# A hybrid encoder layer on one core: the residual factor folded into the roots of the norms, and GpSimd's scaling of the tokens removed

## The chip, the core and the metric

The kernel runs on one core of one Trainium2 chip. The metric is the device time of one execution in microseconds. A core has five engines which work beside one another, each through its own queue in order: TensorE (PE in the profile), VectorE (DVE), ScalarE (ACT), GpSimd (POOL) and SyncE (SP, here only a queue of transfers). They wait for one another by semaphores alone, and the kernel writes each wait out.

## The reference

One layer on 512 tokens of width 1024. Three groups of heads make a `mix`: a pooling group (256 columns), chunked attention (384) and an S5 state space (384). Then:

```python
heads = concat(rms_norm(y_pool, g_pool), rms_norm(y_attn, g_attn), rms_norm(y_ssm, g_ssm))
h = layer_norm(DN_ALPHA * x + heads @ w_out, ln1_g, ln1_b)      # DN_ALPHA = 2 ** 0.25
combine = route(h, w_router, router_bias)                       # grouped top 2 of 16 experts
ffn = moe(h, combine, w_exp_gate, w_exp_up, w_exp_down)
ple = sigmoid(h @ w_ple_gate) * (p @ w_ple_proj)
x = layer_norm(DN_ALPHA * h + ffn + ple, ln2_g, ln2_b)
```

`rms_norm(x)` is `x / sqrt(mean(x*x) + 1e-5) * g`, `layer_norm` subtracts the mean and divides by `sqrt(var + 1e-5)`, then applies gain and bias. All is float32.

## The kernel before

The order of the work is written out by hand, one program for each engine. Its parts are, in order of time: the projections and the state space (to about 105 us), attention and gating (to 137), the weighting of values and the output projection with the first layer norm (137 to 208), the ple gate and the routing (208 to 268), sixteen experts (268 to 425), and the last sums and the second norm. Tokens are worked in four tiles of 128 (`NT = 4`).

What matters here is the passage from the heads to the first norm.

The output projection is `heads @ w_out` with the heads in `hdT` (eight pieces of 128 rows, in region_e) and the weights `w_o` (region_b, eight pieces). The rms norms aren't applied to the heads. Instead the projection is made per group (pool, state space, attention) into separate PSUM banks, and when DVE gathers the three groups it multiplies each by `rms_r`, the inverse root for that token and group (`stt` at L1765: `xh = bank * rms_r + xh`, group by group). `xh` (region_f) holds the tokens by rows; it comes by a transfer that SyncE issues at 111 us, and GpSimd multiplies it by alpha, tile by tile, in `scale_x` (L570). DVE waits for `x_scaled` before it adds to a tile.

For the roots, squares of the heads have to be summed per token and group. ScalarE writes squares of pieces of the heads: the first of a group into `ssum[group]` (region_g), the others into one of two buffers `sq2` (in region_a), each with `sq_done` + 1. GpSimd adds the others to `ssum` in `add_squares` (L566), five times, each waiting for a count of `sq_done` (2, 3, 5, 7, 8) and giving `sq_added` + 1. As there are but two buffers, ScalarE waits for `sq_added` 1, 2 and 3 before it writes the square in L812 and the ones of the second and third `pv_copy` (L761 copies the weighted values, L762 squares them). GpSimd's program in this part is in order: the pool windows, a wait for `xh_in`, four `scale_x`, five `add_squares`, an iota for a later part. PE sums the columns of `ssum` with matmuls against ones (L1192, `sum_squares`), put between the matmuls of the projection for tile 0 (L1176, `mix_part`). It waits for `sq_added` 3 before the first of them, and for `sq_added` 5 and `pv_evac` 3 before the attention group. Before that stretch PE runs `weigh_values` (L1092), three pairs of heads.

ScalarE, after its last square, copies five pieces of the heads (L822), five of `w_out` (L825) and four of w_ple_gate (L828) into a rounded upper part, and waits for `pe_sq`, the last sum of squares. Then it takes the three square roots (L835), for which it loads a table; the bias is the tile `eps_t`. DVE subtracts the upper parts to get lower parts: w_ple_gate (L1729 casts, L1716 subtracts), heads (L1733), `w_out` (L1724; two pieces after `pe_mix` 1, three after `pe_mix` 2, which PE gives as it is done with a group of tile 0, for they overwrite `w_o` in place). Then it waits for the roots, takes their reciprocal (L1744), waits for the gain and bias of the norm (`ln_in`), and gathers tile 0: L1765 three times for each half, statistics (L1770, L1771), ScalarE's root of the variance (L860, bias `eps_t`), and `normalise_rows` (L1749 to L1752), which gives `h_ready`. PE goes on with tiles 1 to 3 (L1187 for the split matmuls, L1176 for the attention group), each half waiting for `wo_read`, DVE's reading of the banks before it.

SyncE's queue in this part: `w_out` and the tokens at 110 and 111 us, w_ple_gate in three transfers (the last behind the pool group's matmuls, `pe_pm` 2), w_ple_proj and `pT` behind the gating, then (waiting for `ssm_done` 6 and `sq_done` 8) the gain and bias of the norm, then eight transfers of zeros, and, as `h_ready` comes, the rows of h. Later, the first expert weights wait for `pe_wo` 8, the others for PE's progress.

Of the kernel before, what the change touches and what calls it, by code (L numbers as in the profile page):

```python
# [19 lines left out]
ALU = mybir.AluOpType  # L20
ACT = mybir.ActivationFunctionType
AX = mybir.AxisListType

P = 128
D = 1024
T = 512
NT = T // P
KD = D // P
POOL_W, ATT_W, SSM_W = 256, 384, 384
# [10 lines left out]
ALPHA = 2.0 ** 0.25  # L40
EPS = 1e-5
# [63 lines left out]
def trunk(nc, io, out):  # L105
    with ExitStack() as ctx:
        def sb(name, shape, dt=F32):
            return ctx.enter_context(nc.sbuf_tensor(name, shape, dt))

        def sem(name):  # L110
            return ctx.enter_context(nc.semaphore(name))
# [18 lines left out]
        ln_mv = sb("ln_mv", [P, NT, 2])  # L130
        ln_rs = sb("ln_rs", [P, NT, 2])
# [3 lines left out]
        rms_r = sb("rms_r", [P, 3, NT])  # L135
# [40 lines left out]
        xh = RF[:, :].rearrange("p (t d) -> p t d", t=NT)  # L176
# [85 lines left out]
        bank = [ctx.enter_context(nc.psum_tensor(f"bank{i}", [P, 512], F32)) for i in range(8)]  # L262


        def dram(name, shape, dt=F32):
# [13 lines left out]
        r_s = rt[:, 0:NT * NE]  # L279
        r_sel = rt[:, 1024:1024 + (NT + 1) * NE].rearrange("p (t e) -> p t e", t=NT + 1)  # L280
        eps_t = sb("eps_t", [P, 1])


        io_t = sb("io_t", [P, 2 * NT], I32)
# [21 lines left out]
        S = {n: sem(n) for n in (  # L306
            "xw_hi_set xw_lo_set x_in4 wq_in wo_hi_set wo_lo_set pe_mix wpg0_in x_in0 x_in1 x_in2 x_in3 wqk_in wv_in wup_in small_in par_in rb_in gp_in wglu_in rc_in "
            "wo_in wpg_in wpp_in ln_in xh_in "
            "const_set dve_step act_step gp_step uT_done qk_done pool_in_done v_done rates_in bx_ready bxT_done "
            "kern_in kern_done rot_ready xrot_done "  # L310
            "u_out u_back m0_in s_ready s_moved y_evac y_out y_back yin_ready gelu_done glu_lo_set glu_sig ssm_done "
            "pool_ready pool_mixed pe_u pe_qk pe_pool pe_v pe_bxT pe_kern pe_x pe_s pe_pt pe_pv pe_pm pe_y "
            "pe_glu s_read s_max p_exp p_norm pt_evac pv_evac sq_done sq_added pe_sq rms_sqrt x_scaled wo_read pe_wo "
            "ang trig rt_by_token sel_ready gu_hi_set gu_lo_set z_ready ln_sqrt h_ready pe_hT hT_evac h_out0 h_out1 h_out2 h_out3 pe_rt sig_rt pe_cnt slots_ready inv_put "
            "inv_back tok_ready ye_zero ple_hi_set ple_lo_set pe_pg pe_pp ple_sig ple_done "
            "e_in0 e_in1 e_in2 e_in3 hg_in0 hg_in1 hg_in2 hg_in3 ye_out0 ye_out1 ye_out2 ye_out3 pe_hgT hgT_evac pe_gu silu_done a_ready "
# [152 lines left out]
        def _(gp):  # L469
# [8 lines left out]
            g = nc.gpsimd  # L478
# [25 lines left out]
            while m < NC:  # L504
# [11 lines left out]
                t = tmp_g[:, 0:Q * m].rearrange("p (q c) -> p q c", q=Q)  # L516
# [26 lines left out]
            a, b2 = pl_s[:, 0], pl_s[:, 1]  # L543
# [19 lines left out]
            def add_squares(i, group, r):  # L563

                gp.wait_ge(S["sq_done"], (2, 3, 5, 7, 8)[i])
                g.tensor_tensor(ssum[group], ssum[group], sq2[:, r, :], ALU.add).then_inc(S["sq_added"], 1)  # L566
                gp.wait_ge(S["sq_added"], i + 1)

            def scale_x(t):
                g.tensor_scalar(xh[:, t, :], xh[:, t, :], ALPHA, None, ALU.mult).then_inc(S["x_scaled"], 1)  # L570

            gp.wait_ge(S["xh_in"], 16)
            for t in range(NT):
                scale_x(t)
            add_squares(0, 1, 0)
            add_squares(1, 1, 1)
            add_squares(2, 0, 0)
# [73 lines left out]
        def _(ac):  # L651
            a = nc.scalar
# [100 lines left out]
            def pt_copy(h):  # L753
                for u, (_, o, w) in enumerate(PT_UNITS):
                    k = 3 * h + u
                    ac.wait_ge(S["pe_pt"], k + 1)
                    a.activation(probT[h // 2][:, h % 2, o:o + w], bank[PT_BANKS[k % 3]][:, 0:w], ACT.Copy).then_inc(S["pt_evac"], 1)
# [74 lines left out]
                gate_upper(k)  # L832
            ac.wait_ge(S["pe_sq"], 1)
            for g in range(3):
                a.activation(rms_r[:, g, :], bank[4][:, g * NT:(g + 1) * NT], ACT.Sqrt, bias=eps_t[:],  # L835
                             scale=[1.0 / POOL_W, 1.0 / SSM_W, 1.0 / ATT_W][g]).then_inc(S["rms_sqrt"], 1)
            ac.wait_ge(S["sq_added"], 5)
            gate_upper(PG_ORDER[4])

            def hT_copy(t):  # L840
                for u in range(2):
                    ac.wait_ge(S["pe_hT"], 2 * t + u + 1)
                    a.activation(hT[:, 4 * u:4 * u + 4, t * P:(t + 1) * P], bank[4 + u][:].rearrange("p (k t) -> p k t", k=4),
                                 ACT.Copy).then_inc(S["hT_evac"], 1)

            def hidden_upper(t):
                ac.wait_ge(S["hT_evac"], 2 * t + 2)
                a.activation(h_hi[t][:].rearrange("p (k t) -> p k t", k=KD), hT[:, :, t * P:(t + 1) * P], ACT.Copy).then_inc(S["ple_hi_set"], 1)
# [8 lines left out]

            for t in range(NT):
                ac.wait_ge(S["z_ready"], t + 1)
                a.activation(ln_rs[:, t, 0:1], ln_mv[:, t, 1:2], ACT.Sqrt, bias=eps_t[:]).then_inc(S["ln_sqrt"], 1)  # L860
                if t >= 1:
                    hT_copy(t - 1)
                if t == 1:
                    hidden_upper(0)
# [106 lines left out]
        def _(pe):  # L971
# [36 lines left out]
            def qk_split(n, w, w_hi, w_lo, width, parts):  # L1008

                _, m = QK_ORDER[n]  # L1010
                dst = bank[QK_BANKS[n]][:]
                for k in range(2):
                    mm(dst, w[:, k, m * P:(m + 1) * P], xT[:, k, :], start=(k == 0), stop=False)
                pe.wait_ge(S["xw_hi_set"], parts)
                for x in (ux_hi, ux_lo):
                    for k in range(6):
                        mm(dst, w_hi[:, k * width + m * P:k * width + (m + 1) * P], x[:, k * T:(k + 1) * T], start=False, stop=False)  # L1017
                pe.wait_ge(S["xw_lo_set"], parts)
                for k in range(6):
                    last = mm(dst, w_lo[:, k * ATT_W + m * P:k * ATT_W + (m + 1) * P], ux_hi[:, k * T:(k + 1) * T], start=False, stop=(k == 5))  # L1020
                last.then_inc(S["pe_qk"], 1)
# [464 lines left out]
        def _(dv):  # L1486
            v = nc.vector
# [3 lines left out]
            def link(ins):  # L1491

                n[0] += 1
                ins.then_inc(S["dve_step"], 1)
                dv.wait_ge(S["dve_step"], n[0])
# [7 lines left out]
                link(tt(o_i, o_i, t, ALU.add))  # L1503

            link(v.memset(eps_t[:], EPS))

            dv.wait_ge(S["rates_in"], 16)
            dv.wait_ge(S["act_step"], 1)
# [209 lines left out]
            def gate_lower_of(i):  # L1718
                dv.wait_ge(S["ple_hi_set"], i + 1)
                gate_lower(PG_ORDER[i])  # L1720
# [27 lines left out]
            def normalise_rows(t, signal, sqrt_signal, count):  # L1748
                link(v.reciprocal(ln_rs[:, t, 1:2], ln_rs[:, t, 0:1]))  # L1749
                link(ts(xh[:, t, :], xh[:, t, :], ln_mv[:, t, 0:1], ln_rs[:, t, 1:2], ALU.subtract, ALU.mult))  # L1750
                link(tt(xh[:, t, :], xh[:, t, :], lng, ALU.mult))
                tt(xh[:, t, :], xh[:, t, :], lnb, ALU.add).then_inc(S[signal], 1)  # L1752

            def hidden_lower(t):
                dv.wait_ge(S["ple_hi_set"], len(PG_ORDER) + t + 1)
                tt(h_lo[t][:].rearrange("p (k t) -> p k t", k=KD), hT[:, :, t * P:(t + 1) * P],
                   h_hi[t][:].rearrange("p (k t) -> p k t", k=KD), ALU.subtract).then_inc(S["ple_lo_set"], 1)

            for t in range(NT):
                dv.wait_ge(S["x_scaled"], t + 1)  # L1760
                for half_ in range(2):
                    dv.wait_ge(S["pe_wo"], 2 * t + half_ + 1)
                    cols = slice(half_ * 512, half_ * 512 + 512)
                    for group in range(3):
                        last = stt(xh[:, t, cols], bank[WO_AT[half_][group]][:], rms_r[:, group, t:t + 1], xh[:, t, cols], ALU.mult, ALU.add)  # L1765
                        if group < 2:
                            link(last)
                    last.then_inc(S["wo_read"], 1)
                    dv.wait_ge(S["wo_read"], 2 * t + half_ + 1)
                    link(v.bn_stats(ln_st[:, t, 6 * half_:6 * half_ + 6], xh[:, t, cols]))  # L1770
                v.bn_aggr(ln_mv[:, t, :], ln_st[:, t, :]).then_inc(S["z_ready"], 1)  # L1771
                dv.wait_ge(S["ln_sqrt"], t + 1)
                normalise_rows(t, "h_ready", "ln_sqrt", t + 1)
                if t == 0:
                    gate_lower_of(1)
                    gate_lower_of(2)
                elif t == 1:
                    gate_lower_of(3)
                    hidden_lower(0)
                elif t == 2:  # L1780
                    gate_lower_of(4)
# [310 lines left out]
```

## Time and profile before

| | |
|---|---|
| median of 3 runs | 450.97 us (450.64 to 451.47) |
| profiled execution, first to last instruction | 454.6 us |
| PE busy | 433.9 us, 95% |
| DVE busy | 343.7 us, 76% |
| ACT busy | 231.7 us, 51% |
| POOL busy | 120.6 us, 27% |
| chain that ended last, by engine | PE 74%, DMA 11%, DVE 6%, POOL 4%, ACT 3% |
| by line, among others | DMA region_f<-in_x 4%, POOL region_f L570 3% |

An engine's busy share says how much it works, not whether it holds the others up. The chain that ended last is followed back from the last instruction: at each step to what released it, or to the instruction before it on the same engine. Times in the views are microseconds from the start of the span. Tiles are named by the region that they lie in. The granted clock is that of PE as a share of 2.4 GHz. The end of a matmul is modelled, so busy times of neighbouring matmuls overlap a little.

### The profile page before, as it was taken

To read this page: it belongs to the slowest core of one execution; us is meant where nothing else is said; L and a number is where in the kernel's file an instruction comes from. 1 tells how busy PE (TensorE), PEld (TensorE's weight loads), DVE (VectorE), ACT (ScalarE), POOL (GpSimd) and SP (SyncE) were. 2 spreads that over 40 slices of the span, in tenths; PEclk is the share of its full clock that TensorE was granted. 3 is DMA by queue.
4 is the path that set the end of the run, shared out by engine and by line. 5 is a ranking of instruction groups with operands and counts; after the bars stand their busy time and mean duration, and the time that the engine had idled before them with its cause. 6 is when DMAs were issued, how large, how long until landed. Compare 5 with 4: busy or idle time off the path is not lost.

```text
span 454.6 us, 5546 instructions
## 1 busy us (share of the span) xinstructions
PE 433.9 (95%) x1983; PEld 307.7 (68%) x1983; DVE 343.7 (76%) x531; ACT 231.7 (51%) x371; POOL 120.6 (27%) x146
## 2 busy tenths in 40 slices
PE   7999999999997899999999999999999999999891
PEld 4777664587673446777687877777777777777651
DVE  3999949877749769998487265868878777789777
ACT  4721352161985930214213055778887777789522
POOL 2820387290049400000006420121212232111200
PEclk9999999999999699999999999999999999999997
DMA  8992115316996751110950149999999999850593
GB/s 284 430 358 76 46 18 110 69 53 169 408 389 236 267 196 48 46 46 13 388 204 0 7 127 427 405 422 420 413 393 369 371 362 375 324 214 21 198 230 145
DMA packets 33242, 103.16 MB, mean 227 GB/s; under 512 B 16060, under 2 KB 17260, under 8 KB 26048
## 3 DMA queue, kind: packets, MB, share of 16 engines
q1 hardware_dynamic: 24064, 91.74, 52.6%
q0 software_dynamic: 5600, 9.44, 6.7%
q10 hardware_dynamic: 3552, 1.65, 1.3%
q8 instruction: 15, 0.25, 0.2%
q14 instruction: 11, 0.09, 0.1%
HBM read 95.39 MB, written 17.86 MB: 249 GB/s over the span
## 4 chain that ended last, share of the span: by engine, by line
PE 74%; DMA 11%; DVE 6%; POOL 4%; ACT 3%; issue 1%; DVEq 0%; SPq 0%; ACTq 0%
PE bank L1373 8%; PE bank L1176 7%; PE bank L977 6%; PE bank L1187 5%; PE bank L1345 5%; DMA region_f<-in_x 4%; DMA region_b<-in_w_exp_down 4%; PE bank L1350 4%; PE bank L1354 4%; PE bank L1358 4%; PE bank L1260 3%; PE bank L1261 3%; PE bank L1262 3%; POOL region_f L570 3%; PE bank L992 2%; PE bank L1017 2%
## 5 line engine op out<-in xcount | busy, mean ns | idle before, releaser
L1176 PE MATMUL bank<-region_b,region_e 128*128 128x512 f32 x68 | 35.8, 650 | 3.6 <-POOL region_g L566 3.6
L1350 PE MATMUL bank<-gate_up_upper,tokens_upper 128*128 128x512 f32 x96 | 36.3, 459 | 0.0
L587 POOL DMA_INDIRECT slot_scratch<-region_h,slot_i x8 | 8.9, 1115 | 89.8 <-issue 89.8
L600 POOL DMA_INDIRECT expert_scratch<-region_g,region_h x8 | 10.0, 1254 | 79.9 <-ACT region_g L924 79.9
L1930 DVE TENSOR_TENSOR gate_up_lower<-region_a,gate_up_upper 128x1024 fp32r<-128x1024 f32 x24 | 28.0, 1220 | 3.4 <-ACT gate_up_upper L897 3.4
L1354 PE MATMUL bank<-gate_up_upper,tokens_lower 128*128 128x512 f32 x96 | 29.8, 392 | 0.0
L977 PE MATMUL bank<-region_e,region_a 128*128 128x512 f32 x64 | 28.0, 595 | 0.0
L1260 PE MATMUL bank<-ple_gate_upper,hidden_upper 128*128 128x512 f32 x64 | 25.7, 401 | 0.0
L897 ACT ACTIVATE gate_up_upper<-region_a 128x1024 fp32r<-128x1024 f32 x24 | 23.7, 1061 | 3.3 <-DMA region_a<-in_w_exp_down 3.3
L1350 PEld LDWEIGHTS bank<-gate_up_upper,tokens_upper 128*128 128x128 f32 x96 | 18.1, 189 | 10.4 <-issue 5.7
L1262 PE MATMUL bank<-ple_gate_upper,hidden_lower 128*128 128x512 f32 x64 | 25.0, 390 | 0.0
L1261 PE MATMUL bank<-ple_gate_lower,hidden_upper 128*128 128x512 f32 x64 | 24.9, 390 | 0.0
L1358 PE MATMUL bank<-gate_up_lower,tokens_upper 128*128 128x512 f32 x96 | 24.5, 390 | 0.0
L977 PEld LDWEIGHTS bank<-region_e,region_a 128*128 128x128 f32 x64 | 12.0, 190 | 14.6 <-issue 14.4
L856 ACT ACTIVATE region_h<-bank 128x512 f32<-128x512 f32 x8 | 4.8, 598 | 32.8 <-PE bank L1262 32.8
L1025 PE MATMUL bank<-region_a,region_e 128*128 128x384 f32 x64 | 21.5, 489 | 0.0
L860 ACT ACTIVATE ln_rs<-ln_mv,eps_t 128x1 f32<-128x1 f32 x4 | 1.2, 295 | 39.3 <-DVE ln_mv L1771 39.3
L1176 PEld LDWEIGHTS bank<-region_b,region_e 128*128 128x128 f32 x68 | 12.7, 202 | 12.0 <-issue 11.5
L1354 PEld LDWEIGHTS bank<-gate_up_upper,tokens_lower 128*128 128x128 f32 x96 | 18.0, 188 | 4.0
L1358 PEld LDWEIGHTS bank<-gate_up_lower,tokens_upper 128*128 128x128 f32 x96 | 18.0, 188 | 3.7
L1373 PE MATMUL bank<-down_upper,act_upper 128*128 128x512 f32 x60 | 19.8, 411 | 0.8 <-DVE down_lower L1937 0.7
L1922 DVE TENSOR_TENSOR tokens_lower<-bank,tokens_upper 128x256 fp32r<-128x256 f32 x16 | 6.8, 424 | 17.9 <-ACT tokens_upper L890 17.9
(385 smaller groups left out, 1158.4 us busy)
## 6 DMA issues: line engine op xcount, KB each, us to landing
region_a<-in_w_exp_gate SPq DMA_DIRECT2D x8, 1024.0 KB
region_a<-in_w_exp_up SPq DMA_DIRECT2D x8, 1024.0 KB
region_a<-in_w_exp_down SPq DMA_DIRECT2D x8, 1024.0 KB
region_b<-in_w_out SPq DMA_DIRECT2D x1, 4096.0 KB, 16.0
expert_scratch<-zero_scratch SPq DMA_DIRECT2D x8, 512.0 KB, 9.9
region_b<-in_w_exp_gate SPq DMA_DIRECT2D x4, 1024.0 KB
region_b<-in_w_exp_up SPq DMA_DIRECT2D x4, 1024.0 KB
region_b<-in_w_exp_down SPq DMA_DIRECT2D x4, 1024.0 KB
```

The costliest lines, as they stand in the source:

```text
L897: a.activation(gu_hi[:].rearrange("p (u n) -> p u n", u=2)[:, :, 2 * c * DE:2 * (c + 1) * DE], ebuf[b][:, 0:4096].rearrange("p (u n) -> p ...
L977: last = mm(bank[bank_i][:], w[:, k, m * P:(m + 1) * P], xT[:, k, :], start=(k == 0), stop=(k == KD - 1))
L1176: last = mm(bank[WO_AT[half][group]][:], hdT[:, k, t * P:(t + 1) * P], w_o[:, k, half * 512:half * 512 + 512], start=(i == 0), stop=(i == ...
L1187: mm(bank[WO_AT[half][group]][:], x[:, (t - 1) * P:t * P], w[:, half * 512:half * 512 + 512], start=(i == 0), stop=(i == len(terms) - 1))
L1260: mm(bank[PG_AT[k % 2]][:], h_hi[t][:, x], pg_hi[:, w], start=(c == 0), stop=False)
L1261: mm(bank[PG_AT[k % 2]][:], h_hi[t][:, x], pg_lo[:, w], start=False, stop=False)
L1262: last = mm(bank[PG_AT[k % 2]][:], h_lo[t][:, x], pg_hi[:, w], start=False, stop=(c == KD - 1))
L1350: mm(out_, x_hi[r][:, k * P:(k + 1) * P], w_hi[:, k], start=False, stop=False)
L1354: mm(out_, x_lo[:, k * P:(k + 1) * P], w_hi[:, k], start=False, stop=False)
L1358: last = mm(out_, x_hi[r][:, k * P:(k + 1) * P], w_lo[:, KD - KS + k], start=False, stop=(k == KS - 1))
L1373: last = mm(bank[banks[half]][:], x[r][:, k * P:(k + 1) * P], w[:, k * D + half * 512:k * D + half * 512 + 512], start=(i == 0), stop=(i = ...
L1930: tt(w_lo[:, :, at:at + 2 * DE], w[:, :, at:at + 2 * DE], w_hi[:, :, 2 * c * DE:2 * (c + 1) * DE], ALU.subtract).then_inc(S["gu_lo_set"], 1)
```

## The change

The norm does not change when its input is divided by alpha, if the epsilon under its root is divided by alpha squared. So x is no longer multiplied; the mix is divided by alpha instead, by making the rms roots alpha times larger (the scale under the root times alpha squared, and its epsilon too), and the first layer norm's root takes `EPS / ALPHA ** 2`. Two tiles of one column hold the new epsilons, each set by a memset on DVE. `eps_t` stays for the second norm. GpSimd's `scale_x` and the semaphore `x_scaled` are gone, and DVE waits once for `xh_in` instead.

```diff
         eps_t = sb("eps_t", [P, 1])
+        eps_rms = sb("eps_rms", [P, 1])
+        eps_one = sb("eps_one", [P, 1])
...
-            def scale_x(t):
-                g.tensor_scalar(xh[:, t, :], xh[:, t, :], ALPHA, None, ALU.mult).then_inc(S["x_scaled"], 1)
-
-            gp.wait_ge(S["xh_in"], 16)
-            for t in range(NT):
-                scale_x(t)
             add_squares(0, 1, 0)
...
             for g in range(3):
-                a.activation(rms_r[:, g, :], bank[4][:, g * NT:(g + 1) * NT], ACT.Sqrt, bias=eps_t[:],
-                             scale=[1.0 / POOL_W, 1.0 / SSM_W, 1.0 / ATT_W][g]).then_inc(S["rms_sqrt"], 1)
+                a.activation(rms_r[:, g, :], bank[4][:, g * NT:(g + 1) * NT], ACT.Sqrt, bias=eps_rms[:],
+                             scale=[ALPHA ** 2 / POOL_W, ALPHA ** 2 / SSM_W, ALPHA ** 2 / ATT_W][g]).then_inc(S["rms_sqrt"], 1)
...
-                a.activation(ln_rs[:, t, 0:1], ln_mv[:, t, 1:2], ACT.Sqrt, bias=eps_t[:]).then_inc(S["ln_sqrt"], 1)
+                a.activation(ln_rs[:, t, 0:1], ln_mv[:, t, 1:2], ACT.Sqrt, bias=eps_one[:]).then_inc(S["ln_sqrt"], 1)
...
             link(v.memset(eps_t[:], EPS))
+            link(v.memset(eps_rms[:], ALPHA ** 2 * EPS))
+            link(v.memset(eps_one[:], EPS / ALPHA ** 2))
...
             for t in range(NT):
-                dv.wait_ge(S["x_scaled"], t + 1)
+                if t == 0:
+                    dv.wait_ge(S["xh_in"], 16)
```

## Rows read from the trace of the kernel before

**Rows 1.** Waits of PE, 111 to 455 us: total, times, longest.

```profile
PE bank L1176 <- POOL region_g L566: 3.6, 1, 3.6
PE bank L1345 <- issue: 0.7, 1, 0.7
...
PE bank L1187 <- DVE region_f L1765: 0.6, 1, 0.6
```

**Rows 2.** The page: granted clock of PE in tenths, 40 slices of 11.4 us.

```profile
PEclk9999999999999699999999999999999999999997
```

**Rows 3.** Chain that ended last, in order of time, 130 to 170: start, us, what.

```profile
131.22 8.87 POOL region_f L570 x3
140.17 3.19 POOL region_f L570
143.36 1.68 POOL region_g L566
...
147.31 1.60 POOL region_g L566
149.05 2.04 PE bank L1176 x2
...
155.56 0.97 PE bank L1176 x2
...
156.64 0.97 PE bank L1176 x2
...
166.19 0.58 ACT rms_r L835 x3
```

**Rows 4.** ScalarE in order of time, 137 to 162: start, duration, instruction, [idle before].

```profile
137.70 0.62 ACT L770 ACTIVATE region_a<-region_h 128x512 f32<-128x512 f32 x1
...
139.94 0.68 ACT L810 ACTIVATE region_g<-bank,vec 128x512 f32<-128x512 f32 x1
...
145.06 0.69 ACT L812 ACTIVATE region_a<-bank,vec 128x512 f32<-128x512 f32 x1 [4.45 <-POOL region_g L566]
...
148.94 0.69 ACT L761 ACTIVATE region_e<-bank,vec 128x512 f32<-128x512 f32 x1 [0.50 <-POOL region_g L566]
...
150.00 0.52 ACT L822 ACTIVATE heads_upper<-region_e 128x384 fp32r<-128x384 f32 x1
...
156.79 3.89 ACT L828 ACTIVATE ple_gate_upper<-region_c 128x1024 fp32r<-128x1024 f32 x4
160.70 1.28 ACT L835 ACT_TABLE_LOAD   x1
```

**Rows 5.** Durations of two lines, ns: shortest/median/longest, first and last start.

```profile
L566 POOL TENSOR_TENSOR region_g<-region_g,region_a x5: 1469/1696/2131, 143.3 to 151.2; 128x512 f32<-128x512 f32 x5
...
L1716 DVE TENSOR_TENSOR ple_gate_lower<-region_c,ple_gate_upper x8: 1215/1219/2171, 140.8 to 202.2; 128x1024 fp32r<-128x1024 f32 x8
```

**Rows 6.** Stretches: length, busy PE, PEld, DVE, ACT, POOL, clock, DMA, GB/s.

```profile
138.30:145.40 7.10, 7.10 (x50) 3.22 (x48) 7.00 (x6) 2.65 (x6) 7.02 (x4) 1.00 0.78 286
145.40:149.05 3.65, 0.01 (x2) 0.03 (x1) 3.62 (x3) 2.70 (x6) 3.49 (x3) 0.93 0.43 166
...
148.50:148.75 0.25, 0.00 (x0) 0.00 (x0) 0.25 (x1) 0.00 (x0) 0.25 (x1) 0.64 0.02 8
...
149.05:155.56 6.51, 6.51 (x13) 3.41 (x14) 4.86 (x6) 6.51 (x11) 4.10 (x3) 0.51 0.70 237
```

**Rows 7.** Transfers issued between 104 and 215: KB each, median us to landing.

```profile
region_c<-in_w_ple_gate SPq DMA_DIRECT2D x1, 1024.0 KB, 6.2
...
region_h<-in_ln SPq DMA_DIRECT2D x2, 512.0 KB, 4.6
```

**Rows 8.** VectorE in order of time, 150 to 167.

```profile
150.55 3.93 DVE L1733 TENSOR_TENSOR heads_lower<-region_e,heads_upper 128x384 fp32r<-128x384 f32 x5 [0.57 <-ACT heads_upper L822]
...
162.83 3.50 DVE L1724 TENSOR_TENSOR out_lower<-region_b,out_upper 128x1024 fp32r<-128x1024 f32 x3 [2.77 <-PE bank L1176]
```

**Rows 9.** VectorE at the start of the kernel.

```profile
0.86 0.06 DVE L1505 MEMSET eps_t<- 128x1 f32 x1 [0.86 <-PEq L2085]
4.85 0.20 DVE L1510 TENSOR_TENSOR region_b<-region_b 128x36 f32<-128x36 f32 x1 [3.94 <-ACT region_b L667]
```

More of the change, by code:

```diff
@@ L312, in trunk @@
             "pool_ready pool_mixed pe_u pe_qk pe_pool pe_v pe_bxT pe_kern pe_x pe_s pe_pt pe_pv pe_pm pe_y "
-            "pe_glu s_read s_max p_exp p_norm pt_evac pv_evac sq_done sq_added pe_sq rms_sqrt x_scaled wo_read pe_wo "
+            "pe_glu s_read s_max p_exp p_norm pt_evac pv_evac sq_done sq_added pe_sq rms_sqrt wo_read pe_wo "
             "ang trig rt_by_token sel_ready gu_hi_set gu_lo_set z_ready ln_sqrt h_ready pe_hT hT_evac h_out0 h_out1 h_out2 h_out3 pe_rt sig_rt pe_cnt slots_ready inv_put "
```

## The prediction

> **What bounds the kernel now.** I read three views, in this order. First the waits of TensorE (PE) over the last three quarters of the span: after 111 us it waits for another engine only in small pieces, none over 0.7 us, except once, 3.6 us for GpSimd (POOL) in front of L1176 [rows 1]. PE is the bound, and its own stalls are what can be won. Second, the page's granted clock: one slice of forty shows a dip, and it is the slice that follows that stall [rows 2]. Third, the chain that ended last, in order of time: it is PE nearly everywhere, but from 131.22 to 148.91 us it runs through GpSimd: four multiplications of the tokens (L570) and then three additions of squares (L566), and only then L1176, the first matmul of the output projection [rows 3]. Half a page of the trace decides this case, so I rebuilt that piece engine by engine.
>
> **What is removed.** The four L570 instructions took 8.87 and 3.19 us, with gaps 131.22 to 143.36, and GpSimd takes its work in order, so the first `add_squares` began at 143.36 [rows 3]. What did it need? `sq_done` 2, the second square of ScalarE (ACT), over at 137.70 + 0.62 = 138.32 [rows 4]. GpSimd is 5.0 us late. Two others then wait: ScalarE 4.45 us in front of L812 (for `sq_added` 1) [rows 4], and PE for `sq_added` 3.
>
> New times of the additions: one lasts 1.47 to 2.13 us, median 1.70, in all five records, all beside the same casts and subtractions of VectorE (DVE) that they will meet now [rows 5]. First addition 138.4 to 140.1. ScalarE finishes L810 at 139.94 + 0.68 = 140.62 [rows 4], finds `sq_added` 1 set and does L812 until 141.3 (0.69 us), which is `sq_done` 5. Second addition 140.2 to 141.9, third 141.9 to 143.6. With the longest record for all three, and 0.07 us between, it is 138.4 + 6.5 = 144.9.
>
> What is late next? PE itself: it is busy without a gap until 145.4 with `weigh_values` [rows 6], which doesn't depend on the additions. So `sq_added` 3 is there 1.8 us before PE asks for it, 0.5 us with the longest records. The other conditions of L1176 are older: the copies of the pool heads and the sigmoids stand before L810 in ScalarE's queue, and `wo_in` has long landed. The stall of 3.65 us between 145.40 and 149.05 [rows 6] goes but for a hand-over of some 0.05: **3.6 us**.
>
> **What comes with it.** During the stall the granted clock fell: it is 1.00 until PE stops, 0.64 in the quarter microsecond from 148.50, after 3.1 us without a matmul, then 0.50, the 1.2 GHz level of the two, and 0.51 over the whole of 149.05 to 155.56 [rows 6]. In that stretch PE did three pairs (a projection matmul and a sum of squares) of the first group, 6.51 us; the next pair, at the full clock, takes 156.64 - 155.56 = 1.08 us [rows 3]. Three at 1.08 are 3.24. If PE isn't idle, nothing before it drops the clock: gain 3.27; I take **3.2**, since the first pair carries some start-up. Only with both parts is the sum 6.8; the stall alone would be 3.6.
>
> **Is the gain kept up to 169.44?** There PE starts L1187 after 0.6 us of waiting for DVE's L1765 [rows 1], and that hangs on three queues, which now start earlier by different amounts.
> - ScalarE: its last pair L761, L762 will start when `weigh_values` ends, 145.45 instead of 148.94, and L822, 1.06 us later [rows 4], at 146.5: 3.5 us earlier, not 6.8. Its copies follow with no wait, so the table load for the root ends at 160.70 + 1.28 - 3.5 = 158.5 [rows 4]. The root is wanted when PE's sums are done: it began at 166.19 [rows 3], now 159.4. Slack 0.9 us. The weights w_ple_gate which those copies read are on time: the last transfer is issued behind the pool matmuls, just before `weigh_values`, and takes 6.2 us [rows 7], so it lands by 145.5; the first copy comes at 156.79 - 3.5 = 153.3 [rows 4].
> - DVE: it ends its six long casts and subtractions by 150.0 as before, or somewhat sooner. L1733, 3.93 us for five beside the last addition [rows 8], now runs where GpSimd is done: 3.9 at most. Then two L1724 (1.22 each) and one L1716 (1.22 [rows 5]) after ScalarE's copy at 154.4: ready for the last three L1724 at 155.6 if all goes well; at worst 150.0 + 3.9 + 2.4 + 1.2 = 157.5. These three wait for PE anyway, at 162.83 before [rows 8], now 156.0. They end 3.50 us later, and the root was done 0.44 us after that (166.19 + 0.58 against 166.33) [rows 3, 8]. Cost: nothing likely; at worst 1.5 - 0.44 = 1.1 us.
> - The two transfers of the norm's gains (`ln_in`) are issued when `sq_done` is 8, at 146.8 instead of 150.19, and landed after 4.6 us [rows 7]; wanted behind the root, at 160.2.
>
> The wait of 0.6 us stays, it moves along.
>
> **After 169.44.** PE has no larger wait than 0.7 us [rows 1], and every transfer from there on (the hidden rows, the expert weights, gathers and scatters) is released by a semaphore of PE, DVE or ScalarE which moves with them; no clock time is fixed. The expert weights are a dense stream, but its first transfers wait for `pe_wo` 8, so it starts earlier by the same amount. I let the whole 6.8 us through.
>
> **What is added.** Two memsets on DVE in its first microsecond. One takes 0.06 us, and DVE then waits 3.94 us for the rates [rows 9]: nothing; uncovered it would be 0.3 us. The scales and biases of the roots are other values for the same seven instructions: nothing. DVE's wait for `x_scaled` becomes one for `xh_in`, set before 131.22 [rows 3]: nothing. DVE's L1711 and L1713, which ran beside the multiplications, may be quicker by tenths, but feed nothing that is late.
>
> **A rule against it.** What the rows show: L1716 takes 1.22 us alone and up to 2.17 beside GpSimd, an addition between 1.47 and 2.13 [rows 5]. So the two hinder one another, and the additions move to an earlier part of DVE's same queue. By the durations of the five records the third addition is done before PE asks, and the gain is 6.8 us. The Trainium skill (SBUF — State Buffer, section "Who interferes with whom") has it that the port pair of the two is locked for a whole instruction and the loser is fully blocked. Taken at its hardest, each addition waits out a whole subtraction, and the gain would be 5.7. The rows lie nearer to the first reading: a subtraction beside an addition is stretched by 0.95 us at most, not by its whole 1.5 to 2.
>
> **Rivals.**
> 1. The additions are starved. Each of the three that PE needs waits out a full L1716: 1.47 + 1.22 = 2.69, three are 8.1 and end at 146.5. PE then waits 1.1 us; in the stall of before it kept the full clock through 3.1 us of waiting [rows 6]. The time: 6.8 - 1.1 = 5.7 gained, 445.3. With DVE late by up to 1.1 on top, 446.4. For it: the additions meet the casts from the first to the last. Against: five records show at most 2.13. Chance 0.08.
> 2. The clock falls anyhow, or falls at another place (a wait I haven't seen). Then only the stall is won: 3.6, 447.4. For it: ScalarE and DVE have under a microsecond of slack. Against: PE kept 1.00 through all the half-width matmuls before the stall [rows 6]. Chance 0.08.
> 3. No change: the multiplications weren't what kept the additions late. It would need another release for the first addition; the times of `sq_done` exclude it. 450.97, chance 0.02.
> 4. Slower: the `ln_in` transfers. They are now issued while w_ple_proj and the last of the inputs still arrive. If they took so long that they landed after 163, DVE's L1765 and with it PE would stand still for over 3.1 us where it waits 0.6 now; the clock would fall there, and PE would run the following stretch at 0.50, costing 3.2 more as it did here. A landing at 163.4 would give back 3.2 + 3.2 = 6.4, and from 163.8 on the gain is gone; one at 165.4 gives 6.8 - 5.2 - 3.2 = -1.6, 452.6. The point is a landing time of 17 us (from 146.8 on) instead of 4.6 [rows 7]. Chance 0.02.
>
> **How the numbers follow.** The profiled execution spans 454.6 us; the median of the three runs shown is 450.97, 0.8% less, another execution, with the recording on. 3.6 + 3.2 = 6.8 us of 454.6 are 6.7 of 450.97: 444.2 us. My case has a chance of 0.80 with a range of its own from 443.3 (the 0.6 us in front of L1187 gone, and 0.3 between executions) to 445.3 (DVE 1.1 late). With rival 1 the range reaches 446.4, which leaves out 0.12. Downwards I take 0.2 more, for the hand-overs: 443.1 to 446.4. About 0.2% (0.9 us) is what a measurement can tell from no change: faster 0.95, same 0.03, slower 0.02.
>
> **What would show it.** In the new profile: no L570; the first L566 at 138.4, a semaphore's delay after the second square; ScalarE with no wait in front of L812; PE from `weigh_values` to L1176 without a gap; no dip in the line of the clock; L1187 at 162.7. Wrong would be: PE waiting for L566 still (rival 1), a dip elsewhere (rival 2), a longer wait in front of L1187 whose releaser is DVE after ScalarE's table load, or after L1724, or `ln_in` (my slack was mis-sized), or a start of L1187 at 162.7 with an end that isn't 6.8 us earlier, which would mean that the expert stage has a bound that I don't see.

## The result

The changed kernel takes 449.14 us, median of 8 runs (448.83 to 449.67), beside 451.32 for the kernel before (8 runs, 450.64 to 453.16). The ratio is 0.9944, interval 0.9922 to 0.9966: faster by 2.2 us between the medians, 2.5 by the ratio. Forecast were 6.7 us and 444.2, with a range from 443.1 to 446.4. The sign is right; the size is a third of the forecast, and the time lies outside the range.

The profiled execution of the changed kernel spans 447.2 us, against 454.6 before: 7.4 us, more than the forecast. So the traces and the timed runs tell two stories, and that is the subject of what follows. First, what the trace of the changed kernel shows. The stretches (columns as in [rows 6]):

```profile
138.30:145.40 7.10, 7.10 (x51) 3.32 (x49) 7.00 (x6) 5.16 (x9) 5.67 (x4) 1.00 0.79 290
145.40:149.05 3.65, 3.65 (x13) 2.01 (x14) 3.62 (x3) 3.57 (x8) 3.50 (x3) 1.00 0.70 254
149.05:155.56 6.51, 6.51 (x24) 3.59 (x23) 6.27 (x9) 6.51 (x8) 0.07 (x1) 1.00 1.11 420
```

The stretch in which PE stood still is full of work, and the clock is 1.00 throughout. The page's line of the clock answers [rows 2]:

```profile
PEclk9999999999999999999999999999999999999997
```

GpSimd and ScalarE in order of time, the answer to [rows 3] and [rows 4]:

```profile
138.37 1.27 POOL L568 TENSOR_TENSOR region_g<-region_g,region_a 128x512 f32<-128x512 f32 x1 [36.53 <-ACT region_a L766]
140.15 3.72 POOL L568 TENSOR_TENSOR region_g<-region_g,region_a 128x512 f32<-128x512 f32 x2 [0.51 <-ACT region_a L766]
144.64 3.84 POOL L568 TENSOR_TENSOR region_g<-region_g,region_a 128x512 f32<-128x512 f32 x2 [0.78 <-ACT region_a L758]
...
139.91 0.68 ACT L806 ACTIVATE region_g<-bank,vec 128x512 f32<-128x512 f32 x1
140.48 0.68 ACT L808 ACTIVATE region_a<-bank,vec 128x512 f32<-128x512 f32 x1
...
146.54 2.17 ACT L818 ACTIVATE heads_upper<-region_e 128x384 fp32r<-128x384 f32 x5
...
157.25 1.28 ACT L831 ACT_TABLE_LOAD   x1
159.34 0.57 ACT L831 ACTIVATE rms_r<-bank,eps_rms 128x4 f32<-128x4 f32 x3 [0.81 <-PE bank L1188]
```

The first addition starts at 138.37 (forecast 138.4), the third ends at 143.87 (143.6), ScalarE goes from L806 to L808 without a wait, its copies start at 146.54 (146.5), the table is loaded at 158.53 (158.5), with 0.81 us to spare (0.9). PE's waits after 111 us, the answer to [rows 1]:

```profile
PE bank L1459 <- DMA region_a<-expert_scratch: 0.8, 1, 0.8
PE bank L1341 <- issue: 0.7, 1, 0.7
PE bank L1183 <- DVE region_f L1764: 0.6, 1, 0.6
```

No wait for GpSimd is left; the 0.6 us in front of the split matmuls has moved along, as forecast.

### The profile page after: what moved, and what is told of

Read it like the earlier page. It is cut to its first block, busy times and chain, and to the rows that moved or that the text cites. A ratio compares the mean times of both kernels' runs of the same rounds, so it can differ in the third digit from the quotient of the medians.

```text
span 447.2 us, 5541 instructions
## 1 busy us (share of the span) xinstructions
PE 430.5 (96%) x1983; PEld 306.3 (68%) x1983; DVE 340.9 (76%) x533; ACT 231.6 (52%) x371; POOL 107.9 (24%) x142
## 4 chain that ended last, share of the span: by engine, by line
PE 89%; DVE 5%; ACT 2%; DMA 2%; issue 1%; DVEq 0%; SPq 0%; ACTq 0%
PE bank L1369 9%; PE bank L1172 6%; PE bank L973 6%; PE bank L1341 6%; PE bank L1021 5%; PE bank L1183 5%; PE bank L1346 5%; PE bank L1350 5%; PE bank L1354 5%; PE bank L1256 3%; PE bank L1258 3%; PE bank L1257 3%; PE bank L1325 3%; PE bank L988 2%; PE bank L1013 2%; PE bank L1030 2%
## 5 line engine op out<-in xcount | busy, mean ns | idle before, releaser
L1172 PE MATMUL bank<-region_b,region_e 128*128 128x512 f32 x68 | 32.9, 607 | 0.0
L856 ACT ACTIVATE ln_rs<-ln_mv,eps_one 128x1 f32<-128x1 f32 x4 | 1.2, 295 | 39.3 <-DVE ln_mv L1770 39.3
L1369 PE MATMUL bank<-down_lower,act_upper 128*128 128x512 f32 x64 | 19.9, 391 | 0.0
```

The lines of the kernel that those rows point to most:

```text
L1172: last = mm(bank[WO_AT[half][group]][:], hdT[:, k, t * P:(t + 1) * P], w_o[:, k, half * 512:half * 512 + 512], start=(i == 0), stop=(i == ...
L1369: last = mm(bank[banks[half]][:], x[r][:, k * P:(k + 1) * P], w[:, k * D + half * 512:k * D + half * 512 + 512], start=(i == 0), stop=(i = ...
```

## The experiments

Every timed run comes with its span and mean granted clock, and the time is the span plus 1.7 to 1.9 us in all of them. The kernels of one group ran on one chip beside runs of the kernel before; there were three groups.

### First group: does the trace of before show what its runs do?

**b_again** and **a_again** are the two kernels unchanged.

> The kernel before, unchanged, to see its spans and mean clocks run by run, and a second trace. The profiled run of before spans 454.6 us at clock 0.986, while its timed runs have a median of 451.3. Theory A (the landing of the tokens varies): the tokens land in other runs one to three us earlier than at 131.1, GpSimd's four multiplications start with them, and PE's stall in front of L1176 is 1 to 3 us, mostly too short for the clock to fall. Then most runs have a mean clock of 0.992 or more and a span of 448.5 to 449.5, a few are at 0.986 with 451 and more, and in the new trace the start of L1176 minus 145.4 equals 3.65 less whatever the landing is earlier. Theory B (the landing is fixed, the clock falls in some runs only): the stall is 3.6 in the new trace too, and spans lie at 451 without the dip and at 454.6 with it. Theory C (the recording of the first trace stretched it elsewhere): stall and dip are as in the first trace, and the span is shorter in another stage.

> The changed kernel, unchanged, beside before on this chip. All theories: span 447.0 to 447.9, clock 0.992 to 0.996, PE without a gap at 145.4. Ratio to before 0.994 to 0.996 by theory A; 0.985 to 0.992 if before's runs here mostly have the full stall (theory B).

Measured: b_again 452.17 us (12 runs, 450.31 to 456.30), ratio to the other runs of before 1.0009 (0.9981 to 1.0038). Its spans fall into two heaps: six from 448.6 to 450.0 at clock 0.993 or 0.994, and six from 450.8 to 454.5, five of them at 0.986 to 0.991. a_again 449.51 (448.92 to 450.11), all spans 447.2 to 448.4, clock 0.992 or more, ratio 0.9941 (0.9916 to 0.9966). The trace of b_again was one of the long ones, span 452.8. Its chain in order of time:

```profile
111.71 19.20 DMA region_f<-in_x
130.99 9.12 POOL region_f L570 x4
...
143.10 1.71 POOL region_g L566
...
147.07 1.60 POOL region_g L566
...
148.81 2.05 PE bank L1176 x2
...
151.07 1.52 PE bank L1176 x2
...
152.71 0.97 PE bank L1176 x2
...
153.79 0.97 PE bank L1176 x2
```

All of [rows 3] is here again, with the landing 0.2 us earlier and a stall of 3.4 us, but the clock came back sooner: the first pair takes 2.26 us, the second 1.64, the third already 1.08. The three cost 4.98 us instead of 6.51. So even with the dip its price isn't fixed. Theory B (a stall of 3.6 in all runs) has the short spans against it: 26 of the 39 runs of the kernel before on this chip have spans up to 450.0, with a median of 449.2, 1.6 us above the changed kernel, less than that stall. Theory A needs a trace with a short stall, which came later.

**x_first** keeps the four multiplications and lets the tokens land early:

```diff
-            load(w_o, io["w_out"]..., "wo_in")
             sp.wait_ge(S["s_read"], HEADS)
             load(xh, io["x"]..., "xh_in")
+            load(w_o, io["w_out"]..., "wo_in")
```

> The kernel before, with all four multiplications, but SyncE issues the tokens ahead of w_out instead of behind it (same wait on s_read). Theory A: the tokens have the transfer engines to themselves and land near 120, GpSimd is done with L570 by 133, the additions start at 138.4 as in the changed kernel, and the span is that of the changed kernel, 447.0 to 448.0, with a narrow spread. Theory B and C: the same if the multiplications are early; but if the gain of the changed kernel comes from not having L570 at all (its hindrance of VectorE between 131 and 143), this version stays slower than the changed one by a microsecond or more.

Measured: 449.24 us (448.75 to 449.64), spans 447.0 to 447.8, all at clock 0.992 or more, ratio 0.9949 (0.9930 to 0.9968), the same as a_again's. GpSimd in order of time:

```profile
120.42 11.18 POOL L569 TENSOR_SCALAR region_f<-region_f 128x1024 f32<-128x1024 f32 x4 [18.64 <-DMA region_f<-in_x]
138.29 1.27 POOL L565 TENSOR_TENSOR region_g<-region_g,region_a 128x512 f32<-128x512 f32 x1 [6.69 <-ACT region_a L769]
```

All multiplications are done at 131.6, and the first addition starts at 138.29 like that of the changed kernel. So the work of L570 as such cost nothing here; its place did, and the other order of two transfers in SyncE's queue gives the whole gain of the change.

**scale5** makes the stall longer, by a fifth multiplication (VectorE's last wait for `x_scaled` counts it too, which isn't shown):

```diff
                 scale_x(t)
+            gp.wait_ge(S["x_scaled"], NT)
+            g.tensor_scalar(xh[:, NT - 1, :], xh[:, NT - 1, :], 1.0, None, ALU.mult).then_inc(S["x_scaled"], 1)
```

> The kernel before with a fifth multiplication of 3.1 us on GpSimd (the last tile, by 1.0; the result is the same). The stall grows by 3.1 us in every run. Theory A: from about 2 to about 5 us, so the clock falls now in every run: mean clock 0.984 to 0.988 and a span of before's median run plus 3.1 + 3.2, 455 to 456. Theory B: before has the dip in some runs already, so the median goes up by 3.1 to 6.3. If the clock did not matter, the median would rise by 3.1 alone.

Measured: 457.66 us (5 runs, 456.49 to 459.36), all five at clock 0.983 to 0.986, ratio 1.0133 (1.0096 to 1.0170). The trace has a stall of 6.5 us and three slow pairs of 6.43 us together. The median rises by 6.4 us over before's 451.29, for 3.1 us of work, and the median span of 455.9 is the one that theory A gave (455 to 456): the multiplication, and a dip that most runs of before on this chip don't have.

### Second group: the stall set by hand

Here x_first is the base, so that the landing is early, and multiplications by 1.0 behind the four set the moment at which GpSimd comes free.

```diff
                 scale_x(t)
+            for i, w in enumerate([1024, 1024, 1024, 512]):      # p_3h
+                gp.wait_ge(S["x_scaled"], NT + i)
+                g.tensor_scalar(xh[:, i, 0:w], xh[:, i, 0:w], 1.0, None, ALU.mult).then_inc(S["x_scaled"], 1)
```

p_3 has three whole tiles, p_3h a half one more, p_4 four. In all three VectorE waits for the last of these multiplications before it gathers tile 0, which isn't shown.

> x_first (tokens ahead of w_out, landing at 120.4) with three more multiplications by 1.0 on GpSimd behind the four, so that the last ends near 140.7 whatever the order of the other transfers. PE's stall in front of L1176 should be 1.1 us. Theory A (the gain is the stall, and what varies in before is the landing): x_first plus 1.1, 450.3, clock 0.993 to 0.995 in all runs, spread as narrow as x_first's. Theory D (the stall of any length is paid with some clock loss): more than that.

> As p_3 with one more multiplication of half a tile: GpSimd's last ends near 142.2, stall 2.6 us. Theory A: x_first plus 2.6, 451.8, clock mostly 0.993 to 0.995, if the clock falls only behind a stall of about the 3.1 us that the trace showed. If the clock can fall behind less, some runs lie 1 to 3 us above that, with clock 0.986 to 0.991. Compared with before (median 451.3): if most runs of before have a stall as long as its trace (3.65), this kernel with 2.6 must be quicker than before by 1 us; if they have one of about 2, it is slower by 0.5.

> As p_3 with a whole tile more: GpSimd's last ends near 143.8, stall 4.1 us, half a microsecond longer than in the trace of before. Theory A: the clock falls in all runs, as in the trace of before: x_first plus 4.1 plus up to 3.2, 454 to 456.6, clock 0.985 to 0.990. If the stall and the dip were in most runs of before, before's median would be only 0.5 lower than this one; by theory A it is 3 to 5 lower.

Measured:

| | stall in its trace | median | runs | spans at clock under 0.992 |
|---|---|---|---|---|
| p_3 | 0.5 | 449.98 | 449.51 to 450.76 | 0 of 10 |
| p_3h | 2.0 | 451.87 | 451.18 to 456.56 | 5 of 12 |
| p_4 | 3.7 | 455.93 | 451.28 to 457.59 | 9 of 12 |
| before, same chip | | 452.99 | 450.74 to 456.52 | 17 of 33 |

The stalls came out 0.4 to 0.6 us shorter than planned, since the added multiplications took 2.9 to 3.0 us each, and the first of them began before 132. Between runs without a dip the span follows the stall: a median of 448.2 us for p_3 and 449.8 for the seven such runs of p_3h, 1.6 us more for 1.5 us of stall. The medians of all runs then jump. p_3h, whose trace shows the full clock and 2.0 us, has five runs at a lower clock and spans of 451.7 to 454.8, so its stall or the clock's answer to it differs from run to run. The tokens landed between 119.4 and 119.8 in the three traces; the landing in a run without a trace isn't known. p_4 was to dip in all runs; two spans of 449.4 and 449.8 leave room for a stall of about 2 us and no dip. In so far theory A is wrong. The intervals of the ratios to before are 0.9895 to 0.9957 for p_3, 0.9948 to 1.0021 for p_3h and 1.0001 to 1.0079 for p_4. So p_3 is faster than before, p_4 barely slower, and p_3h isn't told from it. Two signs had been written down for p_3h: quicker than before by 1 us if most runs of before have the long stall, slower by 0.5 if most have one of about 2. It is 1.1 us quicker by the medians, with an interval that holds no change, and p_4 is 2.9 us slower than before instead of 3 to 5. So on this chip the long runs of before are the more frequent: 19 of the 33 spans of before are 450.8 or more. The median of before was 1.7 us above that of the first chip.

**b_look1** is the kernel before once more.

> The kernel before once more, for a third trace and more spans with their clocks. Theory A: if this trace has a span of 449 to 450 and clock 0.993 or more, it shows the tokens landing before 130, GpSimd's last multiplication ending before 142, and a stall under 2.7 us. If it falls near 452 to 454 as the two before, it shows a landing near 131 and a dip. Over its runs, spans at clock 0.993 or more lie at 448.6 to 450, and those under 0.992 at 450.5 or more.

Measured: 452.43 us (10 runs), ratio 0.9995 (0.9955 to 1.0034), and now the trace is one of the short ones, span 449.8, clock 0.994. Its chain:

```profile
111.52 18.59 DMA region_f<-in_x
130.20 10.04 POOL region_f L570 x4
...
142.13 1.27 POOL region_g L566
...
143.47 1.62 POOL region_g L566
...
145.16 2.13 POOL region_g L566
...
147.43 1.10 PE bank L1176 x2
...
148.64 0.97 PE bank L1176 x2
```

and its stretches, columns as in [rows 6]:

```profile
145.50:147.43 1.93, 0.05 (x2) 0.03 (x1) 1.93 (x2) 0.90 (x3) 1.85 (x2) 1.00 0.82 316
147.43:150.81 3.38, 3.38 (x13) 1.95 (x14) 3.35 (x3) 3.38 (x8) 3.30 (x2) 1.00 0.30 107
```

Short spans like this one are the more frequent kind over all, 58 of 100, though not on this chip, with 19 of 43. The tokens landed at 130.11, not 131.13; the three additions took 5.2 us, not 5.6; L1176 started at 147.43, not 149.05. The stall is 1.9 us and the clock doesn't fall: the three pairs take 3.38 us. The landing was expected before 130 and the end of the multiplications before 142; both came 0.1 us later, and the stall was the one expected.

### Third group: three multiplications, and the sums of squares ahead of their matmuls

**scale3** is before without the multiplication of the last tile (`range(NT - 1)` in GpSimd's loop, `min(t + 1, NT - 1)` in DVE's wait). It leaves out the factor on the tokens of tile 3, so its output for that tile is another.

> The kernel before without the multiplication of the last tile: GpSimd does three, the tokens of tile 3 stay unscaled (so that tile's output is another). Tokens land as in before. GpSimd is free 3.1 us earlier, at 139 to 140.3, so the additions end at 145.5 to 146. Theory A (stall of 1.9 to 3.7 us in before, set by the end of the multiplications, plus a dip in some runs): the stall is 0 to 0.6 us in every run, none has a dip, spans 447.2 to 448.6 at clock 0.992 to 0.996, within 0.5 us of the changed kernel run beside it. If something else of the change carried the gain, it stays nearer to before.

Measured: 449.52 us (449.07 to 449.83), ratio 0.9940 (0.9916 to 0.9964), spans 447.3 to 448.0, none with a dip. Its trace, with the tokens landing at 130.2, has no wait of PE for GpSimd. One multiplication less is as good as none.

**a_more** and **a_sums** stand beside one another. The edit of a_sums on the changed kernel:

```diff
-            mix_part(0, 0, 2, lambda i: sum_squares(2, i)).then_inc(S["pe_wo"], 1)
+            for i in range(3):
+                sum_squares(2, i)
             sum_squares(2, 3).then_inc(S["pe_sq"], 1)
+            mix_part(0, 0, 2).then_inc(S["pe_wo"], 1)
```

> The changed kernel again, as the base for the two beside it. Spans 447.0 to 448.4, clock 0.992 to 0.996, times 448.9 to 450.1 as in both earlier groups of runs.

> The changed kernel with PE's four sums of squares of the attention group put ahead of that group's projection matmuls instead of between them. The additions are done at 148.5 in the changed kernel, PE reaches this point at 155, so the sums wait for nothing and the roots can be taken some 4 us earlier. What is late then is DVE's last L1722 (ends at 159.5, against 159.94 for the start of the reciprocal now) and the first half's matmuls (done at 159.0). If that chain is what PE waits 0.6 us for, L1764 starts 0.4 us earlier, PE's wait shrinks to about 0.1, and the median falls by 0.4 to 0.5 us, to 448.9 or so. Rival: the stretch is bound by the three L1764 behind L1722 anyway, or the gain is lost to the second half: no change within 0.2.

Measured: a_more 449.33 us (9 runs, 448.77 to 449.80), ratio to before 0.9944 (0.9923 to 0.9965). a_sums 448.64 us (6 runs, 448.21 to 449.15), ratio 0.9928 (0.9900 to 0.9956); its median is 0.7 us below a_more's, its median span 446.9 against 447.6. That is more than the 0.4 to 0.5 us expected. The ranges overlap and the runs are few, so I call the gain likely, not sure in its size. PE's waits after 111 us in a_sums begin so, and none for DVE's L1766 is among them:

```profile
PE bank L1343 <- issue: 0.7, 1, 0.7
PE bank L1461 <- DMA region_a<-expert_scratch: 0.7, 1, 0.7
```

The 0.6 us is gone. This is the quickest of the kernels tried by its median. Whether the edit would have been worth anything while the additions were late wasn't tried.

**p_4b** is p_4 once more.

> p_4 once more, one look. Ten of its twelve spans were 452.8 to 455.7, two 449.4 and 449.8, with the tokens landing at 119.9. Theory E (GpSimd and DVE hinder one another, so the end of the additions jumps): the stall of this trace differs from the 3.7 us of the first by up to 2 us, in the durations of GpSimd's L576 and L565, not in the landing. If it is again 3.7 and the additions last the same, only the clock's fall is left to vary in this kernel.

Measured: span 455.3, clock 0.986. The stall is 4.0 us; the tokens landed 1.2 us later than in p_4, the second four multiplications again took 12.1 us. So a difference of 0.3, not up to 2. But theory E isn't refuted either: of the 1.2 us by which the tokens were later only 0.3 reached PE, as the first four multiplications took 11.25 us instead of 11.69 and the first three additions 5.2 instead of 5.6. What the two short runs of p_4 did is left open: no trace fell on one.

### The traces added up

A span should be that of the changed kernel, 447.6 us (median of 29 spans), plus the stall, plus what the first three pairs took over 3.35 us, their time at full clock.

| trace | stall | three pairs | sum | span |
|---|---|---|---|---|
| before, the one of the forecast | 3.6 | 6.51 | 454.4 | 454.6 |
| b_again | 3.4 | 4.98 | 452.6 | 452.8 |
| b_look1 | 1.9 | 3.38 | 449.5 | 449.8 |
| scale5 | 6.5 | 6.43 | 457.2 | 457.5 |
| p_3 | 0.5 | 3.37 | 448.1 | 448.3 |
| p_3h | 2.0 | 3.38 | 449.6 | 449.4 |
| p_4 | 3.7 | 5.05 | 453.0 | 453.0 |
| p_4b | 4.0 | 6.51 | 454.8 | 455.3 |

Eight executions, and stall and slow pairs explain each within some 0.5 us, where the spans of the changed kernel themselves run from 447.0 to 448.4. So no more than about that was lost behind 169 us or carried by anything else in the change.

## Why the prediction was wrong, point by point

**The mechanism: right.** PE's stall in front of L1176 was the multiplications' doing, and goes with them. scale3 and x_first show it from two sides: less of L570, or L570 earlier, gives the time of the changed kernel.

**The terms in the profiled execution: right.** 3.6 us for the stall and 3.2 for the clock; against the median of the changed kernel's spans, 447.6, the profiled span of 454.6 is 7.0 us more, and the table splits it into 3.6 and 3.16 with 0.2 over. DVE and ScalarE kept to the times given; the 1.1 us at worst wasn't needed, nor did `ln_in` come late.

**The step that failed: "How the numbers follow".** I had 454.6 us beside a median of 450.97, called it "another execution, with the recording on", and scaled the gain by the ratio, from 6.8 to 6.7. But the two terms are events, not shares of the span. The spans of 100 executions of the kernel before in the experiments, over three chips, are of two kinds, with none between 450.3 and 450.8: 58 have a median of 449.4, 42 have one of 452.8. Over 447.6 that is 1.8 us and 5.2 us, as b_look1 shows for the stall alone and b_again for stall and dip. (The mean clock of a run tells the kinds apart less well: four of the long ones have 0.992, b_again's trace among them.) The long kind is 13 of 39 runs on one chip, 24 of 43 on another and 5 of 18 on the third. The trace I read was at 454.6 one of the longest; two of the 100 are longer. So in the sum 3.6 + 3.2 both terms were mis-sized for the typical run: the stall was 1.9 us where b_look1 shows it, and the clock's part was nothing. Runs of the short kind can't give back more than that; those of the long kind give back 3.2 us or more.

That could have been seen. The profiled span was 3.1 us above the slowest run shown (451.47), and a run's time has to hold its span. So, unless the recording itself had lengthened it, at least 3.1 us of what the trace shows had not happened in any of the three timed runs (for the changed kernel it didn't: its profiled executions took 449.1 to 449.8 us, no longer than its others), and the clock's dip, priced at 3.2, was the obvious candidate. Without it the forecast is 3.6 us and 447.4, which was the number of rival 2. For the stall the runs were no help but the sum is: with 1.8 us between span and time (known now), the profiled execution was 5.4 us above the median, so that 6.8 - 5.4 = 1.4 us were left to gain, against 2.2 us measured, where before's median was 451.32.

**The range** took its bounds from what the change might fail to do, and none from what the kernel before might not be doing. Rival 1 (starved additions) and rival 4 (`ln_in`) didn't happen: the three additions took 1.27 to 2.1 us each and the roots found everything ready. Rival 2's time, 447.4, was given for a clock that falls anyhow; it is nearer to the result by luck, for a reason that the rival didn't name. Rival 3 needed another release and had none.

**Why the stall has two sizes.** Between b_look1 and the first trace L1176 starts 1.6 us apart. The landing of the tokens accounts for 1.0 of them, the quicker multiplications and additions for the rest. The kept traces show how the rest comes about. An addition that meets a long cast or subtraction of VectorE ends about 1.12 us after the end of that instruction; the third addition does so in seven of the eight traces of the table (scale5's meets none). The question is which instruction it meets. The first two lines are of the trace of the forecast, the other two of b_look1:

```profile
142.63 1.28 DVE L1729 CAST ple_gate_upper<-region_c 128x1024 fp32r<-128x1024 f32 x1
146.03 1.75 DVE L1729 CAST ple_gate_upper<-region_c 128x1024 fp32r<-128x1024 f32 x1
...
142.15 1.80 DVE L1729 CAST ple_gate_upper<-region_c 128x1024 fp32r<-128x1024 f32 x1
143.98 2.18 DVE L1716 TENSOR_TENSOR ple_gate_lower<-region_c,ple_gate_upper 128x1024 fp32r<-128x1024 f32 x1
```

146.03 + 1.75 + 1.12 = 148.90 and 143.98 + 2.18 + 1.12 = 147.28 are the ends of the third addition, one instruction of VectorE apart. In b_look1 the first addition started at 142.13, just ahead of the second cast at 142.15, in the first trace at 143.3, behind it. p_3h is like b_look1 (142.12, cast at 142.27, stall 2.0 us); b_again and p_4 are like the first trace (143.1 and 143.8, casts at 142.40 and 143.07, stalls 3.4 and 3.7). A small difference in the landing can so become a step in the stall, and no trace has a stall between 2.0 and 3.4 us.

**What stays open.** Whether this step is what parts the two kinds of the 100 runs isn't shown, since only the traced executions show their additions; the gap between their spans fits. Nor is it shown why an equal stall was followed by a short dip in one execution and a long one in another.

## What to carry to other kernels

Before costing a change from a profiled execution, put its span beside the timed runs. If it is longer than the slowest of them, the difference is something the typical run doesn't do: look for it among the very terms you hope to win, above all a rare stall and a dip of the clock, and take it out of the gain rather than scaling it.

Work on a side engine costs nothing until a queue behind it is late for a join; then removing it, shortening it and starting it earlier are worth the same, and the order of two loads may be the cheapest of the three.

## What the runs showed of the hardware

A stall of about the same length has different prices. After 3.4 us of waiting the three pairs took 4.98 us, after 3.7 us 5.05, after 3.6 and after 4.0 us 6.51. In p_4 the clock stayed full through the whole wait and fell only when PE had begun again, while in the first trace it fell at 148.5, before that:

```profile
145.80:149.49 3.69, 0.04 (x2) 0.03 (x1) 3.65 (x3) 2.74 (x6) 3.53 (x3) 1.00 0.43 165
149.49:154.54 5.05, 5.05 (x13) 2.78 (x14) 4.48 (x6) 5.05 (x10) 4.10 (x3) 0.66 0.57 169
```

So a wait of 1.9 or 2.0 us cost itself alone in the two traces that show one, and one of 3.4 or more cost 1.6 to 3.2 us on top, in the records here.

GpSimd's multiplication of 128x1024 floats took 2.77 us in x_first and 2.80 in b_look1 where VectorE did next to nothing beside it, and 3.08 to 3.20 in the first trace beside VectorE's work; its addition of 128x512 took 1.27 us at best and up to 2.17. On VectorE's side a cast of 128x1024 took 0.68 us at best and 1.76 beside an addition; in the changed kernel's trace both kinds stand next to one another:

```profile
139.84 0.68 DVE L1727 CAST ple_gate_upper<-region_c 128x1024 fp32r<-128x1024 f32 x1
140.56 2.18 DVE L1714 TENSOR_TENSOR ple_gate_lower<-region_c,ple_gate_upper 128x1024 fp32r<-128x1024 f32 x1
142.66 1.76 DVE L1727 CAST ple_gate_upper<-region_c 128x1024 fp32r<-128x1024 f32 x1
144.46 1.23 DVE L1714 TENSOR_TENSOR ple_gate_lower<-region_c,ple_gate_upper 128x1024 fp32r<-128x1024 f32 x1
```

GpSimd's additions in that trace run from 138.37 to 139.64, from 140.15 to 141.66, from 141.73 to 143.87, from 144.64 to 146.81 and from 146.89 to 148.49. The cast at 139.84 and the subtraction at 144.46 started while GpSimd stood still and kept their short times, 0.68 and 1.23 us, though an addition began beside them; the subtraction at 140.56 and the cast at 142.66 found one running and took 2.18 and 1.76. The ends tell it best. The last four additions each end 1.13 us after the cast or subtraction that they met, at 140.52, 142.74, 145.68 and 147.36; of VectorE's instructions that met an addition, the subtraction ends 1.08 us after it and the cast 0.55. The rule that I weighed in the forecast (the Trainium skill, SBUF — State Buffer, section "Who interferes with whom") has it that whoever starts first holds the shared port for the whole instruction and the other is blocked; by that rule, the trace agrees. What was too dear was the price that I gave it in rival 1: 1.47 us for an addition was already a stretched one, and as the two engines take turns, about 1.0 us of a subtraction was left when an addition was issued behind it. The longest addition of the changed kernel took 2.17 us, not 2.69. And that a subtraction is stretched by 0.95 us at most, which the forecast held against the rule, is no evidence against it: when the subtraction was issued, part of the addition was over.
